# Splitting compression inputs straight from PSUM, with the positions in a spare column

**Profile.** How to read it: one execution, slowest core, us unless ns; L and a number is a source line. 1 busy time by engine, 2 the same in 40 slices (tenths; PEclk the granted TensorE clock), 3 DMA queues, 4 the chain that set the end, 5 groups by cost and what they waited for, 6 DMA issues and landing times.

```text
span 332.3 us, 4397 instructions; the slowest of 8 cores (317.0 to 332.3 us)
## 1 busy us (share of the span) xinstructions
PE 303.1 (91%) x1581; PEld 257.5 (77%) x1581; DVE 262.8 (79%) x370; ACT 223.2 (67%) x340; POOL 90.0 (27%) x73
## 2 busy tenths in 40 slices
PE   7799986999999979999999969479999999999991
PEld 3578855999998858888788649358888888888891
DVE  2369999497869699998988599869967868778266
ACT  3267982486579669988999668229866956858420
POOL 3003296053113134924640673920000000000000
PEclk9999999999999999999999999968888888888886
DMA  6898696016761384420059999999999999930001
GB/s 164 283 322 297 196 305 243 2 63 221 238 225 79 121 317 147 177 91 37 0 191 251 334 354 335 342 347 328 348 351 330 321 342 340 348 138 0 0 2 63
DMA packets 12134, 71.39 MB, mean 215 GB/s; under 512 B 1424, under 2 KB 1696, under 8 KB 4944
## 3 DMA queue, kind: packets, MB, share of 16 engines
q1 hardware_dynamic: 11808, 70.36, 62.2%
q0 software_dynamic: 304, 0.74, 1.0%
HBM read 70.57 MB, written 0.52 MB: 214 GB/s over the span
## 4 chain that ended last, share of the span: by engine, by line
PE 68%; DVE 19%; DMA 4%; SPq 3%; POOL 2%; issue 2%; ACT 1%; DVEq 0%; ACTq 0%
PE ps L1271 54%; DVE w_lo L970 9%; DMA x_raw<-x_t 4%; PE ps L1460 4%; PE ps L1432 3%; PE ps L1447 3%; SPq L601 2%; POOL w_lo L699 2%; DVE h L1218 1%; PE ps L1641 1%; SPq L595 1%; DVE h L1207 1%; DVE k_slc L978 1%; DVE pt_lo L1106 1%; DVE kcs L1024 1%
## 5 line engine op out<-in xcount | busy, mean ns | idle before, releaser
L970 DVE TENSOR_TENSOR w_lo<-w_raw,w_hi 128x1024 fp32r<-128x1024 f32 (+3 forms) x120 | 143.9, 1244 | 15.7 <-ACT w_hi L727 14.9
L727 ACT ACTIVATE w_hi<-w_raw 128x1024 fp32r<-128x1024 f32 (+3 forms) x130 | 120.9, 986 | 12.8 <-DMA w_raw<-w_kv 4.7
L1271 PE MATMUL ps<-w_hi,turned_hi 128*128 128x512 f32 (+1 forms) x88 | 35.5, 418 | 3.0 <-DVE turned_lo L1174 2.1
L1271 PE MATMUL ps<-w_hi,turned_lo 128*128 128x512 f32 (+1 forms) x88 | 34.2, 403 | 0.0
L1271 PE MATMUL ps<-w_lo,turned_hi 128*128 128x512 f32 (+1 forms) x88 | 34.1, 403 | 0.0
L699 POOL TENSOR_TENSOR w_lo<-w_raw,w_hi 128x1024 fp32r<-128x1024 f32 x10 | 27.3, 2755 | 23.5 <-ACT w_hi L727 23.5
L1271 PE MATMUL ps<-w_hi,u_hi 128*128 128x256 f32 (+1 forms) x96 | 23.9, 349 | 0.0
L1271 PE MATMUL ps<-w_lo,u_hi 128*128 128x256 f32 (+1 forms) x96 | 23.8, 347 | 0.0
L1271 PE MATMUL ps<-w_hi,u_lo 128*128 128x256 f32 (+1 forms) x96 | 23.8, 347 | 0.0
L1106 DVE TENSOR_TENSOR pt_lo<-ps,pt_hi 128x512 fp32r<-128x512 f32 (+1 forms) x32 | 20.8, 685 | 2.9 <-ACT pt_hi L833 2.8
L1271 PEld LDWEIGHTS ps<-w_hi,turned_hi 128*128 128x128 f32 x88 | 18.3, 212 | 6.1 <-issue 2.5
(11 more groups left out here) (201 smaller groups left out, 685.5 us busy)
## 6 DMA issues: line engine op xcount, KB each, us to landing
w_raw<-w_up SPq DMA_DIRECT2D x16, 1024.0 KB, 16.2
w_raw<-w_down SPq DMA_DIRECT2D x16, 1024.0 KB, 15.6
w_raw<-w_gate SPq DMA_DIRECT2D x8, 1024.0 KB, 6.9
w_raw<-w_q SPq DMA_DIRECT2D x4, 1024.0 KB, 7.2
w_raw<-w_cmp_w SPq DMA_DIRECT2D x4, 1024.0 KB, 6.1
w_raw<-w_branch SPq DMA_DIRECT2D x4, 1024.0 KB, 5.0
w_raw<-w_out SPq DMA_DIRECT2D x4, 1024.0 KB, 13.4
x_raw<-x_t SPq DMA_DIRECT2D x7, 512.0 KB, 14.2
```

The source lines that it names most:

```text
L727: act.activation(hi_of(n)[:, tiles], unit(w_raw, RAW_SLOT, n)[:, tiles], ACT.Copy).then_inc(w_hi_ready, 1)
L970: dve.tensor_tensor(lo_of(n)[:, tiles], unit(w_raw, RAW_SLOT, n)[:, tiles], hi_of(n)[:, tiles], ALU.subtract).then_inc(w_lo_ready, 1)
L1271: done = pe.matmul(to, stat, moving[columns], start=first and n == 0, stop=last and n == 2)
```

**Starting point.**

| | before |
|---|---|
| time, median of 3 runs (range) | 338.52 us (326.19 to 339.17) |
| span of the profiled execution | 332.3 us |
| spans of all cores in it | 317.0 to 332.3 us |
| TensorE busy | 303.1 us (91%) |
| VectorE busy | 262.8 us (79%) |
| ScalarE busy | 223.2 us (67%) |
| GpSimd busy | 90.0 us (27%) |
| chain that ended last | TensorE 68%, VectorE 19%, DMA 4% |

**Task.**

```python
def compress_blocks(blocks, pos, w1, w2):
    h = jax.nn.gelu(jnp.einsum('bclgd,ldf->bcgf', blocks + pos[:, None, :], w1))
    return jnp.einsum('bcgf,fd->bcgd', h, w2)
...
    n_c = (S - NSA_CMP_LEN) // NSA_CMP_STRIDE + 1
    idx = jnp.arange(n_c)[:, None] * NSA_CMP_STRIDE + jnp.arange(NSA_CMP_LEN)[None, :]
    k_cmp = compress_blocks(kc[:, idx], pos_k, w1k, w2k)
    v_cmp = compress_blocks(vc[:, idx], pos_v, w1v, w2v)
```

**Modification.** The copies to SBUF and GpSimd's adds go. ScalarE writes the high parts of the blocks straight from PSUM into block layout, eight instructions of 64x504 for each kind, and VectorE the low parts, likewise; the second kind (value channels) is split behind the queries of the first mixer, ahead of the value groups. The positions are not added to each block: they stand in the spare 64th block column, so that the hidden product gives their contribution as a row of its own. The hidden rows are turned first, so that this row becomes a column, which VectorE adds to all blocks; the gelu then works on the turned form, and ScalarE's copy behind the turn goes.

```diff
-        for g in range(KV):
-            rows = slice(g * HEAD_DIM, (g + 1) * HEAD_DIM)
-            act.activation(kcs[g][0:HEAD_DIM, :], wide(KC_BANK)[rows, :], ACT.Copy).then_inc(kc_staged, 1)
-            act.activation(kcs[g][HEAD_DIM:P, 0:SEQ - 1], wide(KC_BANK)[rows, 1:SEQ], ACT.Copy).then_inc(kc_staged, 1)
+        blocks_high(0)
...
         queries_high("swa")
+        blocks_high(1)
+        positions_high()
         for group in range(len(VALUES)):
...
-            if group in (1, 4):
-                blocks_high(group // 4)
...
-                    pool.tensor_tensor(cx_raw[kind][:, tiles, g * CB:(g + 1) * CB - 1],
-                                       seq[:, 0, :, late:late + CB - 1],
-                                       pos_t[:, kind, tiles].unsqueeze(2).to_broadcast([P, CT // 2, CB - 1]),
-                                       ALU.add).then_inc(cx_ready, 1)
...
+    def block_tokens(kind, g, parity):
+
+        rows = wide((KC_BANK, VC_BANK)[kind])[g * HEAD_DIM:(g + 1) * HEAD_DIM, :]
+        two = rows.rearrange("p (c t two) -> p two t c", t=CT // 2, two=2)
+        return [two[:, parity, :, late:late + CB - 1] for late in range(2)]
+
+    def block_tiles(cx, g, parity):
+
+        rows = cx[parity * HEAD_DIM:(parity + 1) * HEAD_DIM, :, g * CB:(g + 1) * CB - 1]
+        return [rows[:, late * CT // 2:(late + 1) * CT // 2, :] for late in range(2)]
...
         def blocks_high(kind):
...
+            for g in range(KV):
+                for parity in range(2):
+                    for to, found in zip(block_tiles(cx_hi[kind], g, parity), block_tokens(kind, g, parity)):
+                        act.activation(to, found, ACT.Copy).then_inc(cx_hi_ready, 1)
+
+        def positions_high():
+
+            act.wait_ge(pos_in, 16)
+            for kind in range(2):
+                act.activation(pos_places(cx_hi[kind]), pos_values(kind), ACT.Copy).then_inc(pos_hi_ready, 1)
...
         def blocks_low(kind):
...
+            for g in range(KV):
+                dve.wait_ge(cx_hi_ready, 4 * (KV * kind + g + 1))
+                for parity in range(2):
+                    for to, found, high in zip(block_tiles(cx_lo[kind], g, parity), block_tokens(kind, g, parity),
+                                               block_tiles(cx_hi[kind], g, parity)):
+                        dve.tensor_tensor(to, found, high, ALU.subtract).then_inc(cx_lo_ready, 1)
...
-        for g in range(KV):
-            rows = slice(g * HEAD_DIM, (g + 1) * HEAD_DIM)
-            dve.tensor_copy(kcs[KV + g][0:HEAD_DIM, :], wide(VC_BANK)[rows, :]).then_inc(vc_staged, 1)
-            dve.tensor_copy(kcs[KV + g][HEAD_DIM:P, 0:SEQ - 1], wide(VC_BANK)[rows, 1:SEQ]).then_inc(vc_staged, 1)
+        blocks_low(0)
         for name in ("q2", "q3", "v0"):
             split(U[name])
...
         queries_low("swa")
+        blocks_low(1)
+        positions_low()
         for group in range(len(VALUES)):
...
             elif group == TURNED_GROUP + 1:
-                pe.wait_ge(vc_staged, 2 * KV)
+                pe.wait_ge(cx_lo_ready, 2 * 4 * KV)
...
         def gelu_cube():
-            dve.wait_ge(hidden_copied, 1)
+            dve.wait_ge(g_turn_done, 1)
+            turned = ps[:, GT_BANK, :].rearrange("p (f g c) -> p f g c", f=4, g=KV)
+            dve.tensor_copy(pos_row[:, :, :], turned[:, :, :, CB - 1]).then_inc(gelu_step, 1)
+            dve.wait_ge(gelu_step, 1)
+            dve.tensor_tensor(g_in[:, :].rearrange("p (f g c) -> p f g c", f=4, g=KV), turned,
+                              pos_row[:, :, :].unsqueeze(3).to_broadcast([P, 4, KV, CB]), ALU.add).then_inc(gelu_step, 1)
...
         def turn_gelu():
-            pe.wait_ge(gelu_ready, 1)
+            pe.wait_ge(hidden_copied, 1)
```

More of the change, by code:

```diff
@@ L191, in attention_order @@
             "ks_high": [0.48] * 4 * KV, "ks_low": [0.6] * 4 * KV, "kw_high": [1.3], "kw_low": [1.6],
-            "hidden_out": [0.48], "gelu_cube": [1.7], "gelu_tanh": [0.5], "gelu_end": [1.1], "gelu_turn": [0.43], "exp_table": [1.4], "sigmoid": [2.3, 0.95],
-            "gelu_turned": [0.48], "compress": [0.9], "cmp_high": [0.32], "cmp_low": [0.4],
+            "hidden_out": [0.48], "gelu_cube": [2.6], "gelu_tanh": [0.5], "gelu_end": [1.1], "gelu_turn": [0.43], "exp_table": [1.4], "sigmoid": [2.3, 0.95],
+            "compress": [0.9], "cmp_high": [0.32], "cmp_low": [0.4],
             "piece": [0.64] * PIECES, "gate_out": [0.48] * 4,
@@ L199, in attention_order @@
     engines = {"pe": ("project_kw", "project_ks", "gelu_turn", "compress", "turn", "weigh", "scores", "piece", "branch_b", "branch_a"),
-               "act": ("out_part", "o_high", "hidden_out", "gelu_tanh", "gelu_turned", "cmp_high", "ks_high", "kw_high",
+               "act": ("out_part", "o_high", "hidden_out", "gelu_tanh", "cmp_high", "ks_high", "kw_high",
                        "high", "exp", "gate_out", "exp_table", "sigmoid", "split_high"),
@@ L251, in needs @@
                 "kw_high": lambda: {"project_kw": 1}, "kw_low": lambda: {"kw_high": 1},
-                "hidden_out": lambda: {"piece": HIDDEN_PIECES}, "gelu_cube": lambda: {"hidden_out": 1},
+                "hidden_out": lambda: {"piece": HIDDEN_PIECES}, "gelu_turn": lambda: {"hidden_out": 1}, "gelu_cube": lambda: {"gelu_turn": 1},
                 "gelu_tanh": lambda: {"gelu_cube": 1}, "gelu_end": lambda: {"gelu_tanh": 1},
-                "gelu_turn": lambda: {"gelu_end": 1}, "gelu_turned": lambda: {"gelu_turn": 1},
-                "compress": lambda: {"gelu_turned": 1}, "cmp_high": lambda: {"compress": 1},
+                "compress": lambda: {"gelu_end": 1}, "cmp_high": lambda: {"compress": 1},
                 "cmp_low": lambda: {"cmp_high": 1},
@@ L360, in layer @@
     v_cmp = sb("v_cmp", 185, [CB, KV, 2 * HEAD_DIM], F32R)
-    kcs = [sb(f"kcs{i}", 147 + 4 * i, [P, SEQ]) for i in range(2 * KV)]
-    cx_raw = [sb(f"cx_raw{i}", 131 + 8 * i, [P, CT, KV * CB]) for i in range(2)]
     cx_lo = [sb(f"cx_lo{i}", 131 + 8 * i, [P, CT, KV * CB], F32R) for i in range(2)]
@@ L366, in layer @@
     vt_rows = sb("vt_rows", 163, [P, TURNED_TOKENS])
[L367 to L370, removed]
+    g_rows = sb("g_rows", 157, [P, 2 * CMP_HIDDEN])
+    g_in = sb("g_in", 159, [P, 2 * CMP_HIDDEN])
+    g_t = sb("g_t", 161, [P, 2 * CMP_HIDDEN])
+    g_u = sb("g_u", 163, [P, 2 * CMP_HIDDEN])
     g_turned = sb("g_turned", 157, [P, 2, 2, P])
+    pos_row = sb("pos_row", 1.65625, [P, 4, KV])
     sig = sb("sig", 157, [P, 2 * D_MODEL])
@@ L424, in layer @@
     eps_ready = sem("eps_ready")
-    edge_ready = sem("edge_ready")
     pos_in = sem("pos_in")
@@ L438, in layer @@
     t_cmp_ready = sem("t_cmp_ready")
-    kc_staged = sem("kc_staged")
-    vc_staged = sem("vc_staged")
-    cx_ready = sem("cx_ready")
+    pos_hi_ready = sem("pos_hi_ready")
+    pos_placed = sem("pos_placed")
     cx_hi_ready = sem("cx_hi_ready")
@@ L455, in layer @@
     g_turn_done = sem("g_turn_done")
-    g_turned_ready = sem("g_turned_ready")
     cmp_done = sem("cmp_done")
@@ L560, in keys_in, with pos_places, pos_values @@
         return part.rearrange("p (a b) -> p a b", a=2) if what == "win" else part
+    def block_tokens(kind, g, parity):
[5 more added lines that the diff above has]
+        return [rows[:, late * CT // 2:(late + 1) * CT // 2, :] for late in range(2)]
+    def pos_places(cx):
+        return cx[:, :, :].rearrange("p t (g c) -> p t g c", g=KV)[:, :, :, CB - 1]
+    def pos_values(kind):
+        return pos_t[:, kind, :].unsqueeze(2).to_broadcast([P, CT, KV])
     def halves_of(n):
@@ L629, in _ @@
         pool.memset(eps[:, :], LN_EPS).then_inc(eps_ready, 1)
-        for kind in range(2):
-            blocks = cx_raw[kind][:, :, :].rearrange("p t (g c) -> p t g c", g=KV)
-            pool.memset(blocks[:, :, :, CB - 1:CB], 0.0).then_inc(edge_ready, 1)
         pool.wait_ge(xl_ready, len(X_PARTS))
@@ L639, in _ @@
         pool.tensor_copy(xol[:, :, :], xl[:, :, OWN:SEQ]).then_inc(own_copied, 1)
[L642 to L647, removed]
-            for g in range(KV):
-                seq = kcs[KV * kind + g][:, :].rearrange("p (c t two) -> p two t c", t=CT // 2, two=2)
-                for late in range(2):
-                    tiles = slice(late * CT // 2, (late + 1) * CT // 2)
-                    pool.tensor_tensor(cx_raw[kind][:, tiles, g * CB:(g + 1) * CB - 1],
-                                       seq[:, 0, :, late:late + CB - 1],
-                                       pos_t[:, kind, tiles].unsqueeze(2).to_broadcast([P, CT // 2, CB - 1]),
-                                       ALU.add).then_inc(cx_ready, 1)
         pool.wait_ge(q_turned, 2)
@@ L753, in blocks_high @@
         def blocks_high(kind):
-            act.wait_ge(edge_ready, kind + 1)
-            act.wait_ge(cx_ready, 4 * KV)
-            act.activation(cx_hi[kind][:, :, :], cx_raw[kind][:, :, :], ACT.Copy).then_inc(cx_hi_ready, 1)
+            for g in range(KV):
[6 more added lines that the diff above has]
```

(47 more changed lines are left out.)

**Outcome.** New time over old: 1.0187, so slower.

The changed kernel is slower by 1.9%: ratio 1.0187, 95% interval 1.0132 to 1.0242, some 6 us. Its median is 336.98 us (331.31 to 342.57, 4 runs) beside 337.82 us (326.19 to 339.17, 4 runs). Executions of both kernels in which the cores of one die (half of the eight) run at a lower clock stand in these medians but not in the ratio, and the profile of before was of such an execution, so its stages are compared here up to about 195 us only, where the clocks of its dies do not differ.

The account below looks back on a forecast made before the run. VectorE sets the pace up to about 66 us; it gains 3.8 us, but TensorE's fourth value group starts 3.4 us later. Sum: plus 3 us, up to 3 more if the clock falls; 341.5 us predicted, 328 to 345.

Parts of the forecast that it names:

- The main cause: TensorE's fourth value group overwrites the value channels' PSUM bank and waits for all eight subtracts, 5.6 us, until 69.4 us.
- the late start of the fourth group: TensorE's fourth value group, at 65.99 us before, starts 3.4 us later; the delay stays up to the hidden product.
- the gelu part: The earlier turn puts tanh and exponentials behind a window-key projection on TensorE; expected to fit into slack.
- The gain ahead of the wait: On VectorE, what follows comes about 3.8 us earlier; first query low halves end at 63.8 us instead of 67.6.
- the weight splits: Six low-half splits on VectorE, without GpSimd's adds, take 7.0 us instead of 12.80: 5.8 us back.
- VectorE's later start: VectorE waits for ScalarE's first four high halves, 0.61 us each, and so loses about 1.4 us.
- the eight subtracts: VectorE's subtracts, 0.7 us each, take 5.6 us where the four copies took 5.0: 0.6 us more.
- The clock: TensorE stands still for some 7 us, which may lower the clock behind it: up to 3 us more.
- The other side: Small splits run shorter, the fourth group's wait shrinks to nothing and the 3.8 us gain survives: about 334.7 us.

**Why the prediction was right, and where it failed.**

**The main cause.** Forecast was a slower kernel, because the value channels now stay in PSUM until VectorE has split them behind the queries, and TensorE's fourth value group, which overwrites that bank, has to wait for them. That is what happened: TensorE waited 6.61 us, and with nothing changed but the place of these splits, moved ahead of the queries into time in which ScalarE and VectorE stood idle, the kernel went from 1.0187 times the time before to 0.9925 times.

**The size.** The forecast was 3 us more with up to 3 us on top if the clock fell. Measured were 1.0187 times, which on 326 us are 6.1 us: the upper end. That the sum fits is partly luck: the late start of the fourth group was put 1.5 us too long, and the gelu part, put at nothing, cost 1.8 us; up to 1.6 us more came near the end of attention, where nothing was forecast. The predicted time of 341.5 us was 3 us on top of a median of 338.52 us; the median came out at 336.98 us, and a range of 328 to 345 us takes in all but one of the eight times measured, so that the time lies in it says little.

**The gain ahead of the wait.** The forecast said that six weight splits would go from 12.80 to 7.0 us without GpSimd's adds beside them, and that what follows would come 3.8 us earlier. They took 6.47 us, 1.08 each instead of 2.13. Counted from ScalarE's first read of the key channels in PSUM, the queries' low halves started after 24.8 us instead of 29.8, 5.0 us earlier, on the four cores whose clock stayed up; on the other four, where it had fallen between 40 and 46 us (to 0.72 on core 1), they came 3.8 to 4.1 us earlier. The forecast was thus 1.2 us short: the weight splits, VectorE's later start and the eight subtracts (5.2 us, not 5.6) each cost somewhat less than it had put. The Trainium skill (SBUF — State Buffer, section "Who interferes with whom") says that a VectorE instruction with two SBUF inputs contends with a GpSimd instruction that reads SBUF; the 2.13 against 1.08 us agree.

**The late start.** Forecast was 3.4 us later for the fourth value group. Counted from the same first read it started after 32.65 us on the four cores whose clock stayed up, where before it was 30.79 (on six of eight cores): 1.9 us later, as the gain ahead of it was larger than forecast. On the other four it was 2.7 to 3.0 us later.

**The clock.** The forecast allowed up to 3 us. The granted clock was 0.50 behind the idle stretch (66 to 70 us, core 1). With the same wait filled by matmuls whose results are thrown away, the way from the key channels to the gates was 44.5 us, where the changed kernel took 46.8 us on the four cores without the early fall: 2.3 us.

**The step that failed.** The forecast said of the earlier turn of the hidden rows, and of the tanh and exponentials behind it, "I expect that to fit into slack". It did not: from the hidden product to the compressed keys the time went from 15.3 to 17.1 us. With the gelu put back into rows and the positions' addition left out it was 15.3 again, and the kernel 1.0107 times the time before. The turn stands behind the window-key projection on TensorE in both kernels. Before, the gelu ran under that projection; after, it had to start behind it, and TensorE waited 1.55 us for it before the second product. The gelu's own steps would have had room there: they take 4.4 us (the sum of their eight durations), and TensorE was busy with the selected-key projection for 5.9 us from the first of them on. But the tanh began 1.6 us after its input was done, behind weight splits on ScalarE, and the step after the tanh 1.1 us late, behind window-key splits on VectorE. By this estimate it is the order on these two engines, set by the list scheduler, that brought the wait; no run changed that order alone. The exponentials behind the tanh did fit, since the next stage took 19.7 us in both.

**The other side.** For "not slower" the fourth group's wait would have had to vanish by short splits, with some 3.8 us left as a gain. They were not short enough, but with the splits moved the wait did vanish: the way from the key channels to the gates then took 37.6 us, 5.0 less than before. With the gelu in rows as well, and the positions' addition left out, the kernel reached 0.9815 times the time before.

**What to carry to other kernels.**

An operand read in place from PSUM held its bank here until the last reader was done, and TensorE stood 6.6 us for it: look for the next writer of that bank, and put the reads into idle time ahead of it. Where an engine waits in its own order, ask what the step that you move earlier has to stand behind on that engine; a chain that ran hidden under a long block may come out behind it, and there it shares its engines with other work. And price an idle stretch of TensorE with the slow matmuls that follow it: here 6.6 us of waiting brought 2.3 us more. Before you set a difference down to a change, compare the same stage on all cores: here an early fall of the clock on four of them hid 1 us of the gain.

**What the runs showed that was not expected.**

The last part of the loss came from the clock behind a pause that both kernels have, ahead of the selected-key scores. Windows of the kernel before, core 4, and of the changed kernel, core 1:

```profile
122.00:126.00 4.00, 2.12 (x9) 1.51 (x10) 3.90 (x9) 2.19 (x4) 0.00 (x0) 1.00 0.77 279
126.00:130.00 4.00, 4.00 (x19) 3.34 (x18) 3.94 (x10) 4.00 (x8) 1.40 (x2) 1.00 0.02 6
```

```profile
126.00:130.00 4.00, 1.89 (x8) 1.10 (x7) 3.91 (x7) 1.68 (x3) 0.00 (x0) 0.98 0.74 215
130.00:134.00 4.00, 4.00 (x13) 3.09 (x12) 2.73 (x8) 3.98 (x8) 1.20 (x1) 0.59 0.25 98
```

TensorE pauses for about 2 us in both (it works 2.12 and 1.89 of 4 us), waiting for the first sums of the sliding-window output. On this core of before the clock stays at 1.00 behind it; after, it falls to 0.59. The same wait of 2.10 to 2.16 us stands on every core of all six kernels of this case. Where the clock falls behind it, the way from the selected scores to the merged output takes about 67 us instead of 65.5. That is so on two cores of eight before, on all eight after, on five with the value channels split ahead of the queries, on five with the wait filled, on two with the gelu in rows, and on three with the early split and the gelu in rows together. With the same pause it comes or stays away from core to core. What decides it was not tried.
